# Holding back the last twelve weight transfers of a hybrid attention layer until earlier ones have landed

## The edit

Each of the last twelve transfers of the ring (chunks 110 to 121) gets one more wait on SyncE ahead of its issue: the landing of an earlier chunk. Chunks 110 to 115 wait for the one three places ahead of them, 116 and 117 for chunk 112, and 118 to 121 for the one five places ahead. So at most 3 MB is outstanding when one of the 1 MB chunks has been issued, and 1.25 MB when one of the last four has. The wait for the slot stays. Order, sizes, queue and everything on the other engines stay.

```diff
+def landings_before():
+
+    last = NUMBER["wlast", 0]
+    held = {i: i - 3 for i in range(last - 4, last + 2)}
+    held.update({last + 2: last - 2, last + 3: last - 2})
+    held.update({i: i - 5 for i in range(last + 4, last + 8)})
+    return held
+
+
+HELD = landings_before()
...
                 if i + n > RING:
                     sp.wait_ge(chunk_used, i + n - RING)
+                if i in HELD:
+                    place, count = LANDING[HELD[i]]
+                    sp.wait_ge(landed[place], count)
                 first, width = STARTS[ORDER[i]], n * WIDTHS[ORDER[i][0]]
                 sp.dma_start(ring_cols[:, SLOT * (i % RING):SLOT * (i % RING) + width],
                              d["rows"][:, first:first + width]).then_inc(landed[i % RING], 16)
```

## What the kernel has to compute

```python
def layer(h, qpos, past, norm_g, w_in, w_uq, q_norm_g, kv_norm_g, w_uk, w_uv, w_o_a, w_o_b, w_out):
    xn = rmsnorm(h, norm_g)
    aq, ak, av, agate, iq, ik, iw, cq, ckv, kr, bgate, mg = split_proj(xn @ w_in)
    ...
    y_a = (o_a * jax.nn.silu(agate)) @ w_o_a
    ...
    y_b = (o_b * jax.nn.silu(bgate)) @ w_o_b
    g = jax.nn.sigmoid(mg.astype(jnp.float32)).astype(h.dtype)
    m = g[..., :D_MODEL] * y_a + g[..., D_MODEL:] * y_b
    h = h + m @ w_out
    return h, (ak, av, ik, ckv, kr)

y = rmsnorm(h, final_g)
```

## The kernel as it stood

| | before |
|---|---|
| time, median of three | 386.31 us |
| profiled execution: its time | 385.99 us |
| its span on the slowest core | 384.3 us (all cores 381.9 to 384.3) |
| TensorE busy | 310.8 us, 81% |
| VectorE busy / ScalarE busy | 101.8 us / 67.8 us |
| read from HBM | 124.22 MB, 325 GB/s over the span |
| chain that ended last | DMA 54%, TensorE 39%, VectorE 3%, ScalarE 1%, issue 1% |
| transfers of one 1 MB chunk, from issue to landing | 25.1 us |
| transfers of one 256 KB chunk, from issue to landing | 17.6 us |

### Profiler output for the unedited kernel

The page is one execution under the profiler, slowest core; times in us unless marked ns, Lnnn a source line. Parts: engine busy times, 40 slices in busy tenths (PEclk is TensorE's granted clock), DMA queues, the critical chain, the costliest instruction groups (busy, mean ns, idle before and its releaser), DMA issues.

```text
span 384.3 us, 4141 instructions; the slowest of 8 cores (381.9 to 384.3 us)
## 1 busy us (share of the span) xinstructions
PE 310.8 (81%) x1752; PEld 160.7 (42%) x1752; DVE 101.8 (26%) x266; ACT 67.8 (18%) x144; POOL 9.7 (3%) x25
## 2 busy tenths in 40 slices
PE   0199999999489999988869999998676767676774
PEld 0177777448384743322314455642122222343222
DVE  0889943221113795010300130140000010100003
ACT  2763202220205122211130112010020000000002
POOL 2300000000000000002000000000000000000000
PEclk9999999999979999999998999999889898999998
DMA  7999999999999999999999999999999999999981
GB/s 198 318 346 331 332 333 331 337 336 331 329 341 341 327 345 328 336 346 343 343 339 336 351 338 334 350 334 327 341 338 348 348 334 348 338 343 333 339 282 50
DMA packets 10938, 125.11 MB, mean 326 GB/s; under 512 B 1268, under 2 KB 1398, under 8 KB 2728
## 3 DMA queue, kind: packets, MB, share of 16 engines
q1 hardware_dynamic: 10704, 124.42, 96.0%
q10 hardware_dynamic: 216, 0.43, 0.3%
HBM read 124.22 MB, written 0.61 MB: 325 GB/s over the span
## 4 chain that ended last, share of the span: by engine, by line
DMA 54%; PE 39%; DVE 3%; ACT 1%; issue 1%; SPq 0%; ACTq 0%
DMA ring<-in_rows 54%; PE ps L389 18%; PE ps L409 3%; PE ps L410 3%; PE ps L411 3%; PE ps L689 2%; PE ps L419 2%; DVE w_lo L950 1%; PE ps L643 1%; PE ps L617 1%; PE ps L719 1%; DVE x_in L986 1%; PE ps L637 1%; PE ps L654 1%; PE ps L623 1%
## 5 line engine op out<-in xcount | busy, mean ns | idle before, releaser
L389 PE MATMUL ps<-ring,x_own 128*64 128x512 f32 (+1 forms) x576 | 129.8, 589 | 13.8 <-DMA ring<-in_rows 13.8
L389 PEld LDWEIGHTS ps<-ring,x_own 128*64 128x64 f32 x576 | 38.3, 139 | 82.2 <-issue 58.1
L409 PE MATMUL ps<-x_hi,w_hi 128*128 128x256 f32 x144 | 43.2, 300 | 18.1 <-DVE w_lo L950 18.1
L410 PE MATMUL ps<-x_lo,w_hi 128*128 128x256 f32 x144 | 41.9, 291 | 0.0
L411 PE MATMUL ps<-x_hi,w_lo 128*128 128x256 f32 x144 | 41.7, 290 | 0.0
L409 PEld LDWEIGHTS ps<-x_hi,w_hi 128*128 128x128 f32 x144 | 28.8, 200 | 22.8 <-DVE w_lo L950 18.4
L711 PE MATMUL ps<-ring,m_t 128*64 128x512 f32 (+1 forms) x168 | 26.5, 456 | 12.8 <-DMA ring<-in_rows 12.8
L950 DVE TENSOR_TENSOR w_lo<-ring,w_hi 128x512 fp32r<-128x512 f32 x36 | 22.5, 686 | 27.4 <-ACT w_hi L740 27.3
L740 ACT CAST w_hi<-ring 128x512 fp32r<-128x512 f32 x36 | 19.6, 617 | 52.7 <-DMA ring<-in_rows 48.8
L410 PEld LDWEIGHTS ps<-x_lo,w_hi 128*128 128x128 f32 x144 | 28.8, 200 | 0.0
L411 PEld LDWEIGHTS ps<-x_hi,w_lo 128*128 128x128 f32 x144 | 28.8, 200 | 0.0
(11 more groups left out here) (299 smaller groups left out, 254.9 us busy)
## 6 DMA issues: line engine op xcount, KB each, us to landing
ring<-in_rows SPq DMA_DIRECT2D x52, 2048.0 KB, 24.9
ring<-in_rows SPq DMA_DIRECT2D x10, 1024.0 KB, 25.1
ring<-in_rows SPq DMA_DIRECT2D x8, 256.0 KB, 17.6
x_in<-in_rows SPq DMA_DIRECT2D x1, 1040.0 KB, 7.5
x_in<-in_rows SPq DMA_DIRECT2D x1, 1024.0 KB, 11.2
table<-in_rows SPq DMA_DIRECT2D x1, 296.0 KB, 15.4
out_new_kv<-own_kv ACTq DMA_DIRECT2D x1, 216.0 KB, 11.9
out_y<-hg ACTq DMA_DIRECT2D x1, 192.0 KB, 2.6
```

The lines of the kernel that those rows point to most:

```text
L389: last = nc.tensor.matmul(ps[64 * half:64 * half + 64, n % 2, 0:cols.stop - cols.start], x_own[:, k, :], w[:, i, cols], start=k == 0, stop ...
L409: nc.tensor.matmul(out, w_hi[:, k, :], x_hi[:, k, :], start=k == 0, stop=False)
L410: nc.tensor.matmul(out, w_hi[:, k, :], x_lo[:, k, :], start=False, stop=False)
```

## Measured

The kernel needs nearly the same time, 0.25% more.

The changed kernel takes 386.78 us (median of 22 runs), the one before 386.26 us (22 runs): the medians are 0.5 us apart. The ratio, 1.0025 with a 95% interval of 1.0014 to 1.0036, stands for 1.0 us (0.5 to 1.4). So the change costs between 0.5 and 1.4 us. The profiled execution after the change has a span of 386.2 us on its slowest core (core 2; all cores 381.8 to 386.2). That execution took 387.99 us, the profiled one before took 385.99, so the two profiles differ by more than the kernels do. On one of the three chips used here, pairs of cores often ran at a granted clock of 0.90 and took 5 to 7 us longer, with the kernel before too, so runs there are compared by the mean span of the cores with a granted clock of 0.94 and more, called the undisturbed cores.

The account below looks back on a forecast made before the run. Landings, above all chunk 113's, were taken to set the end from 344 us on. Chunk 113 0.4 to 1.0 us earlier, issue free, TensorE's 6.9 us behind it unchanged: 386.3 - 0.7 = 385.6 us, range 384.0 to 387.0.

Parts of the forecast that it names:

- issue costs nothing: On SyncE's held transfers, chunks 110 to 121: the added waits ahead of issue were to add no time to the kernel.
- strongest way to slower: Small chunks: landing-to-first-byte over 3 us starves laggards too; eight gaps of some 0.3 us give 388 us; slower had 0.18.
- the fixed time: From a landing to the first new byte of the transfer it releases: estimated 2 us, below a store's 2.6 us.
- The slack behind chunk 113: TensorE nearly continuous from 370.50 to 377.2 us; a later small chunk moves the end only if over half a microsecond late.
- The gain: Paused engines give laggards rate, some 3% with a tenth paused, so chunk 113 lands 0.4 to 1.0 us earlier.
- The engines ahead paused: In the held chunks, engines over 4 us ahead were to pause and laggards never.
- The 13% that a paused engine is worth to the others: DMA rate over share: 340 GB/s while all work, 384 and 385 with half or fewer, 13% more for each.

## Afterwards

### Why the prediction was wrong

The prediction had the hold gain 0.7 us: engines ahead of the others pause, those behind (the laggards) get some of their rate, chunk 113 (the last 1 MB one) lands 0.4 to 1.0 us earlier, and nothing behind it changes. It forecast 385.6 us with 48% for faster and 18% for slower; the measured 386.78 us against 386.26 (ratio 1.0025, 1.0014 to 1.0036) is slower. That 386.78 lies within its 384.0 to 387.0 us is no merit of the mechanism, as that range held either sign.

**The main cause.** With 1.25 MB outstanding the DMA queues run short between a landing and the arrival of what it releases. The first chunk of that stage, 118, may only be issued when chunk 113 has landed. In the mean of the eight cores it lands 1.77 us after chunk 117, where before the change it came 0.64 us after it: 1.1 us, and TensorE waits for it (1.13 us on the slowest core of the profile). With the small chunks alone held, and the 1 MB ones free, the cores with a granted clock of 0.94 and more took 0.63 +- 0.16 us longer; with the 1 MB chunks alone held they took 0.0 +- 0.15 us longer. With only the small chunks held, at 0.75 MB in place of 1.25, the kernel took 390.6 us, against 386.2 before the change and 386.8 with the whole of it on the same chip, so the loss grows as the outstanding bytes shrink.

**The step that failed** is "issue costs nothing": that an engine with four small chunks (1 MB, 3.1 us) in its queue is safe as long as a landing needs under 3 us to bring new bytes. The prediction named the opposite as its strongest way to slower, and took 2 us for the fixed time. That time was not too short: with the 1 MB chunks one at a time, 1.3 us passed on an undisturbed core between the last packet of one and the first of the next, and three of the four landings came 4.8 to 5.1 us apart for 3.1 us of data, about 1.8 us more. What the trace after the change shows at chunk 118, in the mean of the cores: the four chunks queued at its issue had all landed 2.6 us later, not 3.1; the first engine's share of chunk 118 landed 3.1 us after the issue, and the last engine's 4.4 us after it. So on seven of the eight cores the queued bytes had all landed before any engine had landed its share of the new chunk (on the eighth 0.1 us after). A landing is counted by the slowest of sixteen engines, and so is the next one, and even in a held stage their shares land 1.1 to 1.3 us apart; this spread stood in no term of the prediction. With 1 MB chunks two back, where the same 1 MB is left in the queues, the landings came 3.5 to 3.7 us apart and the cores with a clock of 0.94 and more took 2.4 us longer. Which engine is the slow one for a chunk the traces do not name, so whether it changes from chunk to chunk was not shown.

**The slack behind chunk 113** was read wrongly. The prediction took the 1.94 and 4.97 us of matmuls behind its landing as work, so that only this landing could move the end, and a small chunk's only if it came over half a microsecond late. The 4.97 us hold waits: sixteen such matmuls took 1.90 us where their data lay ready, so 32 need 3.8. On every core the norm started 0.62 to 0.63 us behind the landing of the last small chunk, before the change as after it. There was no room, and the whole loss passed on: the last small chunk landed 1.06 us later behind chunk 113, and the stretch from the first matmul of chunk 113 to the norm grew by the same 1.06, from 6.40 to 7.46 us.

**The gain** is not shown. Chunk 113 landed at 369.51 us in place of 369.75, 0.24 us earlier. Counted from chunk 106 it is 0.56 us (18.09 in place of 18.65), inside the forecast 0.4 to 1.0, but chunk 106, which no hold touches, came 0.3 us late in that execution, and the standard error is near 0.3 us. With the 1 MB chunks left free and only the small ones held, the same stretch took 17.94 and 18.03 us on the two other chips, as much as with the 1 MB chunks held (18.09 and 18.03). That 0.56 won and 1.06 lost give the 0.5 us between the medians is therefore luck. What is sound in the profiles is the balance among the small chunks alone: 0.57 us won from chunk 113 to 117 (2.67 us in place of 3.24), 0.50 lost from 118 to 121 (2.43 in place of 1.93, which would fit engines that now share the rate to the end), and the hole of 1.13 us between.

**What was right.** Before the change the sixteen engines land their shares of one chunk 5.1 us apart, at chunk 106 as at 113. The change brings this down to 2.5 us at chunk 113 and 1.1 at the last. The engines ahead paused: the mean share of chunk 113 landed 1.0 us later than before (367.94 against 366.92 us, while chunk 106 was 0.3 later already).

**What stays open** is the slowest core, which is the one that is timed. In the five runs of each kernel in which all eight cores had a clock of 0.94 and more, holding the 1 MB chunks alone took 381.21 +- 0.23 us against 380.59 +- 0.14, 0.6 +- 0.3 us more, while the average core took no longer. In the profile after the change the slowest core had 251 and 268 GB/s among the 1 MB chunks and took 0.6 us longer over them than the same core in the profile before. So 3 MB outstanding may cost single cores something as well. With the whole change on another chip the average core took 0.3 us longer and the medians were 0.5 us apart.

**The 13% that a paused engine is worth to the others**, taken from the rate over the share while the engines ran out, cannot be carried over as it stands. In a held stage the same share can go with less: with 1 MB chunks two back, four microseconds at a share of 0.98 moved 299 GB/s, where full queues moved 333 at that share.

The Trainium skill, "DMA: Bandwidth & Descriptors", in the section "Why a DMA increments its semaphore by 16 and not by 1", says that the engines of one transfer finish independently and that the semaphore counts them. This case agrees: sixteen counts, 5.1 us from first to last before the change. The Trainium skill, "DMA: Bandwidth & Descriptors", in "Anatomy of one DMA — SWDGE (gpsimd) path", puts the cost of a transfer that does not grow with its bytes at about 2.0 us, for another way of issuing than SyncE's. The run with one 1 MB chunk at a time shows about 1.8 us on top of the 3.1 us of data for three chunks and 2.8 for the fourth; the measurement is used here. That section of the Trainium skill also says that a semaphore is waited for by the issuing sequencer, ahead of the dispatch, and never by the DMA engines. This case agrees: SyncE issued each held transfer 0.06 to 0.09 us after the landing it waited for, so a hold delays the issue for every engine, those whose queue is empty too.

### What to carry to other kernels

A hold on outstanding transfers is a round trip: the rate it allows is the outstanding bytes over the time from issue to the last landing. Here 3 MB over 9.2 us just gave the 340 GB/s of the stream in the mean of the cores, 2 MB over 7.2 us 291, and 1.25 MB over 4.4 to 4.8 us 273 to 298. Reckon the margin by the bytes that are left in the queues at the moment of issue, against the fixed time plus the spread of the engines, not against the fixed time alone. Look for the first transfer behind a tightening of the hold: here the hole opened there. And before a piece of matmuls is counted as work, look at the waits of the weight loads inside it, and at how far behind the last landing the next step starts: here 0.62 us on every core, so there was no slack.

### What the runs showed of the hardware

- With deep queues (a 1 MB chunk took about 25 us from issue to landing), the sixteen engines of a core landed their shares of a chunk 4.7 to 5.3 us apart, in the mean of the cores, from chunk 90 (301 us) to chunk 121 (375 us) in the profile before, neither growing nor shrinking; by core and chunk it was 3.0 to 7.2 us. On the second chip it was 2.4 to 4.4 us by execution, with the same queues. Once only 2 MB were outstanding it was 1.1 to 1.3 us, and with one chunk at a time 0.5 us for three of the four chunks.
- The DMA share can stay at 0.98 while the rate is down to 299 GB/s, where it went with 333 GB/s before the change: read the GB/s beside it.
- Short waits of TensorE near the end can cost more than their sum: in the kernel with 0.75 MB outstanding, after six waits of 3.2 us together, the granted clock fell from 1.00 to 0.50 for the norm on one core, and its matmuls took 2.72 us in place of 1.54; so they did on three of the eight cores.
